# Row-wise squares for the second norm of a hybrid decoder block, and separate bank waits at the first gate and up products

### What does this kernel compute?

```python
D_MODEL = 1024; SEQ = 2048; D_FF = 2816; EPS = 1e-6

def rmsnorm(x, g):
    xf = x.astype(jnp.float32)
    y = xf * lax.rsqrt(jnp.mean(xf * xf, axis=-1, keepdims=True) + EPS)
    return (y * g.astype(jnp.float32)).astype(x.dtype)

def reference(x, ln1_g, w_in, lb_logits, hgrn_norm_g, attn_sinks, attn_norm_g, w_out, ln2_g, w_gate, w_up, w_down, final_g):
    ...
        u = rmsnorm(h, ln1_g[l])
        proj = u @ w_in[l]
        ...
        y_a = hgrn2_mixer(a_q, a_f, a_i, a_g, lower_bounds[l], hgrn_norm_g[l])
        y_b = swa_sink_attention(b_q, b_k, b_v, attn_sinks[l], attn_norm_g[l])
        h = h + jnp.concatenate([y_a, y_b], axis=-1) @ w_out[l]
        u = rmsnorm(h, ln2_g[l])          # the second norm
        h = h + (jax.nn.silu(u @ w_gate[l]) * (u @ w_up[l])) @ w_down[l]
    return rmsnorm(h, final_g)
```

### What does the change do?

The second norm's squares are no longer made chunk by chunk from the channel-major residual. After the residual of 128 tokens has been turned to token-major (`h_turn`), ScalarE squares that row tile and sums it along the row into one number per token (`hss`); this is one 128x1024 instruction in blocks 0 to 2, and two of 128x512 in the last, whose two sums VectorE adds. The root and the reciprocal are taken on 128x4; four small matmuls spread the reciprocals to all partitions in one bank, and ScalarE copies the bank to `factors`. GpSimd's sums, the matmul with ones, the root on 128x512 and the four reciprocals are gone. The steps are spread over slots 2 to 7 of the next block, or over column groups 2 to 7 of gate and up for the last block. In the first two column groups of gate and up, each of the three products that open a bank waits for the one residual add that reads that bank, where all waited for the eighth. The diff:

```diff
 KEY_PRODUCTS, V_TURN, KEYS, UPDATE, OUTPUT, NORM_SUM, NORM_MUL = 2, 3, 3, 4, 5, 6, 7
-H_SUM, H_TURN, H_ROOT, H_SCALE = 0, 2, 6, 10
+H_TURN, H_ROOT, H_SPREAD, H_FACTOR, H_SCALE = 2, 5, 6, 7, 10
 X_LOAD, X_STATS = 12, 24
...
         es = sb("es", [P, 2]); rs = sb("rs", [P, 2, 2]); den = sb("den", [P, 2]); rd = sb("rd", [P, 2])
+        hss, hsum, hln, rhln = (at(n, (P,) + shape, mix_at + 56 * K + 32 * i) for i, (n, shape) in enumerate(
+            (("hss", (TB, 2)), ("hsum", (TB,)), ("hln", (TB,)), ("rhln", (TB,)))))
...
         amask = tile("amask", 19, (P, TB, P))
         cuminv, gateq, ivT, key = (tile(n, 20 + i) for i, n in enumerate(("cuminv", "gateq", "ivT", "key")))
-        acc_main = tile("acc", 20)
+        hdump = at("hdump", (P, D), gu_at)
         forget = tile("forget", 27)
...
             return h_last if it == NSB - 1 else h_main
-        def acc_of(it):
-            return acc_last if it == NSB - 1 else acc_main
...
         s_xtr = sem("s_xtr")
         s_xT = sem("s_xT")
-        s_nsum = sem("s_nsum")
+        s_hss = sem("s_hss")
+        s_hsum = sem("s_hsum")
         s_root = sem("s_root")
         s_rroot = sem("s_rroot")
+        s_hmul = sem("s_hmul")
+        s_hfac = sem("s_hfac")
         s_xuhi = sem("s_xuhi")
...
         s_yalo = sem("s_yalo")
         s_h = sem("s_h")
-        s_hsq = sem("s_hsq")
-        s_hacc = sem("s_hacc")
...
                 eng.wait_ge(s_blk, 3 * (NG * p + NG - (n == 2)))
             elif p == 0:
-                eng.wait_ge((s_osa, s_osb)[n - 3], TB * NSB)
+                eng.wait_ge(*((s_hfac, NSB), (s_osb, TB * NSB))[n - 3])
             else:
...
                               start=True, stop=True)
                 last.then_inc(done, 1)
-            def sums_spread(bank, squares, done):
-                mm(bank[:, :], ones[:, :], squares, start=True, stop=True).then_inc(done, 1)
...
                 if i == 0:
                     pe.wait_ge(s_k, it * 4 + 4)
-                    if it:
-                        pe.wait_ge(s_root, it)
                 if b == 0:
...
                     pe.wait_ge(s_y1, it * HEADS + a)
                 elif it:
-                    pe.wait_ge(s_osa, it * TB)
+                    pe.wait_ge(s_hfac, it)
                 for b in range(TB):
...
                 last.then_inc(s_xtr, 1)
-            def h_sum(it, bank):
-                pe.wait_ge(s_hacc, it * KD + KD)
-                sums_spread(bank, acc_of(it)[:, :], s_nsum)
+            def h_spread(it):
+                pe.wait_ge(s_rroot, it + 1)
+                pe.wait_ge(s_osa, it * TB + TB)
+                spread(X[2], rhln, s_hmul)
             def h_turn(it, b):
+                if b == 0 and it == NSB - 1:
+                    pe.wait_ge(s_h, NSB * KD)
                 if b:
...
                         if a is not None:
                             step(it, a)
-                    if it and slot == H_SUM:
-                        h_sum(it - 1, X[0])
+                    if it and slot == H_SPREAD:
+                        h_spread(it - 1)
                     if it and 0 <= slot - H_TURN < TB:
...
                 if start and g < 2:
                     if p == 0:
-                        pe.wait_ge(s_h, NSB * KD)
+                        pe.wait_ge(s_h, (NSB - 1) * KD + ({A11: 1, A12: 2, S1: 3}, {A11: 4, A12: 8, S1: 5})[g][o])
                     else:
...
                     for o in range(PRODUCTS):
                         ffn_product(p, g, o)
-                    if p == 0 and g == 1:
-                        h_sum(NSB - 1, X[2])
+                        if p == 0 and g == 7 and o == A12:
+                            h_spread(NSB - 1)
                     if p == 0 and 2 <= g < 2 + TB:
-                        pe.wait_ge(s_root, NSB)
                         h_turn(NSB - 1, g - 2)
...
                     if p >= 2:
                         act.wait_ge(s_oacc, it * (PAIRS - 1) + p - 1)
+                    elif it:
+                        act.wait_ge(s_hss, it * TB)
                     A(sqs[min(p, 1)][:, :], oT[p][:, :], ACT.Square).then_inc(s_osq, 1)
...
                   X[0][:, :].rearrange("p (c t) -> p c t", c=4), ACT.Copy).then_inc(s_xT, 1)
-            def h_root(it, bank):
-                act.wait_ge(s_nsum, it + 1)
-                A(factors_of(it)[:, :], bank[:, :], ACT.Sqrt, scale=1.0 / D, bias=epst[:, 0:1]).then_inc(s_root, 1)
+            def h_square(it, b):
+                n = it * TB + b
+                act.wait_ge(s_osb, n + 1)
+                if it == NSB - 1:
+                    staging = stage[b % 2]
+                    if b == 0:
+                        act.wait_ge(s_xn, NSB * TB)
+                        act.wait_ge(s_root, it)
+                    for half in range(2):
+                        if 2 * b + half:
+                            act.wait_ge(s_hss, n + b + half)
+                        A(acc_last[:, :], staging[:, half * T:(half + 1) * T], ACT.Square,
+                          accum_out=hss[:, b, half:half + 1]).then_inc(s_hss, 1)
+                else:
+                    if n:
+                        act.wait_ge(s_hss, n)
+                    A(hdump[:, :], os_[b % 2][:, :], ACT.Square, accum_out=hss[:, b, 0:1]).then_inc(s_hss, 1)
+            def h_root(it):
+                if it == NSB - 1:
+                    act.wait_ge(s_hsum, 1)
+                else:
+                    act.wait_ge(s_hss, it * TB + TB)
+                if it:
+                    act.wait_ge(s_rroot, it)
+                A(hln[:, :], hsum[:, :] if it == NSB - 1 else hss[:, :, 0], ACT.Sqrt, scale=1.0 / D,
+                  bias=epst[:, 0:1]).then_inc(s_root, 1)
+            def h_factor(it):
+                act.wait_ge(s_hmul, it + 1)
+                A(factors_of(it)[:, :], X[2][:, :], ACT.Copy).then_inc(s_hfac, 1)
             def h_turn(it, b):
...
                 act.wait_ge(s_osb, it * TB + b + 1)
                 act.dma_start(ht_scr[it * TB + b, :, :], staging[:, :]).then_inc(s_out[b % 2], 16)
+                h_square(it, b)
             def slots(it):
...
                     if slot == SWA_MUL:
                         swa_hi(it, 0)
+                    if it and slot == H_FACTOR:
+                        h_factor(it - 1)
                     for begin, step in ((P_TURN, p_turn), (SCORE, scores), (PV, pv)):
...
                         if a is not None:
                             step(it, a)
-                    if it and slot == H_SUM:
-                        h_root(it - 1, X[0])
                     if it and 0 <= slot - H_TURN < TB:
                         h_turn(it - 1, slot - H_TURN)
+                    if it and slot == H_ROOT:
+                        h_root(it - 1)
                     if slot == X_STATS:
...
                         wait_unit_used(act, it, n)
                         make_hi(it, n)
-                def square(c):
-                    act.wait_ge(s_h, it * KD + c + 1)
-                    if c >= 2:
-                        act.wait_ge(s_hacc, it * KD + c - 1)
-                    A(sqs[c % 2][:, :], h_of(it)[:, c, :], ACT.Square).then_inc(s_hsq, 1)
                 unit(OUT_B + 1)
-                for c in range(4):
-                    square(c)
                 unit(OUT_B + 2)
                 if following:
...
                     roots(it + 1, 2, TB)
                     x_hi(it + 1, 0)
-                square(4)
                 unit(OUT_B + 3)
                 if following:
                     x_hi(it + 1, 1)
                 else:
                     op_hi(0, T2)
-                square(5)
                 unit(OUT_B + 4)
                 if following:
                     for b in range(2, TB):
                         x_hi(it + 1, b)
-                square(6)
                 if not following:
                     ffn_hi(0, 0)
                     op_hi(0, T1)
                     op_hi(0, T3)
                 unit(OUT_B + 5)
-                square(7)
...
                         if p == 0 and g == 0 and o == S2:
                             op_hi(0, T4)
-                        if p == 0 and g == 1 and o == A22:
-                            h_root(NSB - 1, X[2])
                         if p == 0 and 3 <= g < 3 + TB and o == S1:
                             h_turn(NSB - 1, g - 3)
+                        if p == 0 and g == 6 and o == S4:
+                            h_root(NSB - 1)
+                        if p == 0 and g == 7 and o == S1:
+                            h_factor(NSB - 1)
                         if g == NG - 1 and o == S3:
...
                     if a:
                         dve.wait_ge(s_key, n)
-                    elif it:
-                        dve.wait_ge(s_nsum, it)
                     V.reciprocal(cuminv[:, half], cum[w][:, half]).then_inc(s_inv, 1)
...
                     if it and 0 <= slot - H_TURN < TB:
                         h_turn(it - 1, slot - H_TURN)
-                    if it and 0 <= slot - H_ROOT < TB:
```

(46 more changed lines are left out.)

### What does the profiler show before the change?

How to read it: one execution, slowest core, us unless ns; L and a number is a source line. 1 busy time by engine, 2 the same in 40 slices (tenths; PEclk the granted TensorE clock), 3 DMA queues, 4 the chain that set the end, 5 groups by cost and what they waited for, 6 DMA issues and landing times.

```text
span 2333.5 us, 29887 instructions
## 1 busy us (share of the span) xinstructions
PE 2272.5 (97%) x11336; PEld 1886.6 (81%) x11336; DVE 1355.0 (58%) x2047; ACT 981.0 (42%) x1727; POOL 478.4 (21%) x376
## 2 busy tenths in 40 slices
PE   6999999999999999899999999999999999999998
PEld 5888788878887888678888888778888888888786
DVE  5775588557865786656554544753555555543444
ACT  4554545444544554443333333532433333332422
POOL 1230223122222122332222320000222223200000
PEclk9999999999999999999999999999999999999999
DMA  4222332233323323523232216646232222235463
GB/s 118 83 81 81 109 110 92 94 104 118 96 86 106 103 89 117 183 73 113 86 127 73 91 55 245 229 136 235 90 105 82 93 84 84 81 109 192 138 212 126
DMA packets 217854, 269.87 MB, mean 116 GB/s; under 512 B 12784, under 2 KB 164336, under 8 KB 214896
## 3 DMA queue, kind: packets, MB, share of 16 engines
q1 hardware_dynamic: 215408, 259.58, 33.8%
q10 hardware_dynamic: 2304, 8.39, 0.9%
HBM read 219.69 MB, written 48.23 MB: 115 GB/s over the span
## 4 chain that ended last, share of the span: by engine, by line
PE 81%; DVE 7%; issue 3%; ACT 3%; DMA 3%; POOL 1%; SPq 1%; ACTq 0%; DVEq 0%; POOLq 0%
PE M L1050 9%; PE M L1052 9%; PE M L1051 9%; PE M L758 7%; PE M L760 6%; PE M L759 6%; PE M L1080 3%; PE M L1082 3%; PE M L1081 3%; PE X L1081 3%; PE X L1080 3%; PE X L1082 3%; PE X L1050 3%; PE X L1052 3%; PE X L1051 2%
## 5 line engine op out<-in xcount | busy, mean ns | idle before, releaser
L1536 DVE TENSOR_TENSOR wlo<-raw,whi 128x1024 fp32r<-128x1024 f32 x120 | 161.8, 1348 | 216.9 <-ACT whi L1110 216.9
L758 PE MATMUL M<-uhi,whi 128*128 128x512 f32 x704 | 283.9, 403 | 1.7 <-DVE ulo L1558 1.5
L760 PE MATMUL M<-uhi,wlo 128*128 128x512 f32 x704 | 275.4, 391 | 0.0
L759 PE MATMUL M<-ulo,whi 128*128 128x512 f32 x704 | 274.8, 390 | 0.0
L1950 DVE TENSOR_TENSOR dw_lo<-dw_raw,dw_hi 128x1024 fp32r<-128x1024 f32 x88 | 108.0, 1228 | 263.2 <-ACT dw_hi L1443 262.9
L1050 PE MATMUL M<-t_hi,wu_hi 128*128 128x512 f32 x616 | 240.1, 390 | 1.6 <-DVE wu_lo L1871 0.9
L1052 PE MATMUL M<-t_hi,wu_lo 128*128 128x512 f32 x616 | 240.0, 390 | 0.0
L1051 PE MATMUL M<-t_lo,wu_hi 128*128 128x512 f32 x616 | 239.7, 389 | 0.0
L1443 ACT ACTIVATE dw_hi<-dw_raw 128x1024 fp32r<-128x1024 f32 x88 | 93.3, 1061 | 313.0 <-DMA dw_raw<-in_w_down_dram 309.8
L1871 DVE TENSOR_TENSOR wu_lo<-fraw,wu_hi 128x512 fp32r<-128x512 f32 x132 | 133.1, 1018 | 111.6 <-ACT wu_hi L1386 111.2
L1110 ACT ACTIVATE whi<-raw 128x1024 fp32r<-128x1024 f32 x120 | 126.6, 1055 | 156.4 <-PE M L760 140.2
(11 more groups left out here) (271 smaller groups left out, 5252.2 us busy)
## 6 DMA issues: line engine op xcount, KB each, us to landing
raw<-in_w_in_dram SPq DMA_DIRECT2D x88, 512.0 KB, 3.8
dw_raw<-in_w_down_dram SPq DMA_DIRECT2D x88, 512.0 KB, 3.7
fraw<-in_w_gate_dram SPq DMA_DIRECT2D x44, 512.0 KB, 4.6
fraw<-in_w_up_dram SPq DMA_DIRECT2D x44, 512.0 KB, 4.8
a_scr<-au SPq DMA_DIRECT2D x88, 256.0 KB, 2.0
da_raw<-a_scr SPq DMA_DIRECT2D x88, 256.0 KB, 3.9
raw<-in_w_out_dram SPq DMA_DIRECT2D x32, 512.0 KB, 3.8
xs<-in_x_dram SPq DMA_DIRECT2D x32, 256.0 KB, 4.1
```

The costliest lines, as they stand in the source:

```text
L758: mm(bank, whi[s][:, kb, :], hi, start=first, stop=False)
L759: mm(bank, whi[s][:, kb, :], lo, start=False, stop=False)
L760: return mm(bank, wlo[s][:, kb, :], hi, start=False, stop=last)
L1536: V.tensor_tensor(wlo[s][:, :, :], raw[s][:, :, :], whi[s][:, :, :].bitcast(F32), ALU.subtract).then_inc(s_lo[s], 1)
```

### How long did it take before?

| | |
|---|---|
| time, median of 3 runs | 2338.1 us (2337.46 to 2338.29) |
| the profiled execution | 2335.22 us, its span 2333.5 us |
| mean granted TensorE clock | 0.997 |
| TensorE matmul busy | 2272.5 us, 97% |
| VectorE busy | 1355.0 us, 58% |
| ScalarE busy | 981.0 us, 42% |
| GpSimd busy | 478.4 us, 21% |
| chain of waits | TensorE 81%, VectorE 7%, issue 3%, ScalarE 3%, DMA 3%, GpSimd 1% |

### Faster or slower?

The kernel needs nearly the same time, 0.28% more.

| | before | changed |
|---|---|---|
| median | 2337.2 us (10 runs, 2335.2 to 2340.3) | 2344.4 us (10 runs, 2340.5 to 2346.6) |
| ratio | | 1.0028, 95% interval 1.0018 to 1.0038 |
| profiled execution | 2335.2 us, span 2333.5 us | 2344.9 us, span 2343.1 us |

The account below looks back on a forecast made before the run. TensorE, busy 97% of the span, was taken as the bound. Terms: -6.7 at gate and up, -1.7 and -1.0 in slot 0, +0.5 for ScalarE's added work, about -9 us, giving 2329.2 us, range 2325.8 to 2334.0.

Parts of the forecast that it names:

- TensorE does not wait there: Slots 2 to 5: ScalarE, about half busy, has room for the added squares and table loads without making TensorE wait.
- I price this at 0.5 us: ScalarE's added squares, sum read, table loads and copy, less VectorE's saved reciprocals, were to cost 0.5 us in sum.
- its cost of 2.4 us: Start of gate and up: the first product's 12 matmuls run slowly after the 5.97 us wait, adding about 2.4 us.
- The strongest way to the other side: Slots 2 to 7: ScalarE's squares and table loads hold the attention chain, 7 us per block, about 2350 us; slower 0.03.
- give 6.7 us there: Start of gate and up: 6.0 us of wait and 2.4 us of slow start saved, 1.7 us of waiting kept.
- 1.7 us of waiting: Second product of gate and up: still waits for the last add and its own weight, near 981.4, about 1.7 us.
- The forecast gains of 2.7 us in slot 0: Three earlier blocks: GpSimd-sum wait gone, 1.7 us in all; low-part waits of 0.6 to 0.7 us each shrink, 1.0 us.

### Why was the prediction wrong?

The prediction was 2329.2 us, 8 us below the 2337.2 us of the kernel before; measured were 2344.4 us, 7 us above it. The main cause is one wait that the change creates. In each of the three blocks whose slots carry the norm of the block before, TensorE reaches the spreading product (the four small matmuls that bring the reciprocals to all partitions) before the reciprocal is made, and waits 4.6 us for it, 13.7 us in all; TensorE's clock falls to 1.2 GHz at each of these waits, and TensorE works at half clock for 3.4, 4.6 and 4.9 us. With the turns, squares and root merely one slot earlier, all the work kept, the kernel took 2325.7 us: the order is worth 18.7 us.

- **"TensorE does not wait there" and "I price this at 0.5 us."** This step failed. It priced ScalarE's squares, table loads and root in slots 2 to 5 and the copy behind them. It took ScalarE's and TensorE's idle time in the trace of the kernel before as room for the new work, and asked whether that work would hold up the old steps. It did not follow the new chain to its own consumer. In the changed kernel TensorE turns the last row tile of the residual at 301.6 to 302.7 us, and VectorE copies its second half only at 310.10 us: it lags behind TensorE by most of a slot, which is one group of 24 matmuls with the small steps behind it, some 8 us. That copy and the square, table load, root and reciprocal then need until 314.2 us, and TensorE was at the product at 309.7 us. The lengths could be had from rows of before, the square's from a like instruction; their place in time was not worked out. With the table load taken away, the wait was 3.3 us instead of 4.6: it is as long as what stands in the chain.
- **The half clock was counted where it would be saved and not where it would be made.** The prediction had read its cost of 2.4 us at the 5.97 us wait before the first gate product. At the new 4.6 us waits TensorE works at half clock for 3.4, 4.6 and 4.9 us, which by half of these times costs an estimated 1.7, 2.3 and 2.4 us. That the clock falls behind such gaps agrees with the Trainium skill, TensorE: Matmul & The Clock Gate, section "Why this matters for your kernels", which warns against idle gaps between bursts of matmuls.
- **The strongest way to the other side was half right.** It had ScalarE's work hold the attention chain on which TensorE waits, 7 us in each block. The size was near (5 to 6 us per block). The mechanism was not, as far as it laid the loss on the amount of work: with the same amount one slot earlier the blocks are 239.7 and 239.8 us long, as before the change (239.8 and 239.5 us). But ScalarE's lateness did hold TensorE at one more place: with the spreading product made free of its wait the kernel still took 2336.1 us, and TensorE then waited 7.7 us in three for ScalarE's copy that empties the bank of that product.
- **The bank waits were to let the first gate product start and give 6.7 us there.** The size was about right by luck, for the cause was wrong. With the bank waits alone the time did not move (2337.4 us, ratio 0.9997): the first product started 3.35 us earlier, and the second waited 3.49 us for its weight. With the new norm and the old single wait the time was that of both (2344.0 us). In the changed kernel the last add follows 0.3 us behind TensorE's last group instead of 5.1 us, as ScalarE's squares are gone: they waited for adds, and the conversions that VectorE needed stood behind them. That chain is read from the traces; no run took away the squares alone. The prediction had seen the squares hold back one weight's low part, but left the last add and the second product's weight near their old times and kept 1.7 us of waiting; none is left.
- **A gain that was not foreseen.** Before, ScalarE also waited 2.72 us for GpSimd's sums to free a buffer, and TensorE 2.6 us for the weight made behind it, at 963 us. Both are gone without the sums. In the run with the turns earlier, block 3 to the first gate matmul is 231.9 us instead of 239.0, and gate and up 426.7 instead of 428.1: 8.5 us gained.
- **The forecast gains of 2.7 us in slot 0 came, and did not shorten the blocks.** The wait for GpSimd's sum (1.7 us in all) went, and so did the three waits of 0.6 to 0.7 us for the turned input's low part, a line that only the kernel before has: `PE M L792 <- DVE ulo L1558: 1.9, 3, 0.7`. But with the turns earlier TensorE waited 3.7 us in three for VectorE to read the scores out of their bank, and 2.6 us in three for the copy of the factors, and the blocks are as long as before.

The balance by stages of the profiled runs, up to the end of gate and up: blocks 1, 2 and 3 of the changed kernel are 5.0, 5.6 and 5.7 us longer than in the run with the turns earlier, 16.3 us; that run in turn gains 7.1 us in the tail of block 3 and 1.4 us in gate and up against the kernel before. With a first block that ends 0.8 us earlier, this leaves the changed kernel 7.1 us behind the kernel before. Some 2.5 us more are lost behind that point, where the changed kernel has two half-clock stretches of 3.4 us in the down products. They stand behind waits of 1.97 and 1.81 us for VectorE. Such stretches are not in the down products of the kernel before, which have waits of up to 2.2 us, but came at varying places in four of the five other runs; why one such wait brings the clock down and another does not is open.

A table load took ScalarE 1.28 us in every trace, which is what the Trainium skill states under ScalarE: Activation LUTs, "What ACT_TABLE_LOAD costs". It adds a drain of about 1.38 us; here the root started 0.01 us behind the load, and taking the load away shortened the wait by 1.27 us, so in this queue the measured 1.28 us was the whole price.

### What carries over to other kernels?

Where one engine runs ahead of the others, a new step's consumer on that engine has to be placed by time and not by slot number: take the moment at which the last input is ready on the lagging engine, add the whole serial tail (copy, square, table load, root, reciprocal), and compare it with the moment at which the leading engine arrives. Starting the chain one slot earlier cost nothing here and was worth 18.7 us. An off-path engine's short step can matter through the queue behind it: squares that waited for adds delayed conversions, and these the very add that TensorE waited for; loosening the wait itself gave nothing while the squares were there (2337.4 us).

### What did the runs show of the hardware?

TensorE's clock fell to half behind waits much shorter than 4.6 us, but not behind each of them. In the seven profiled executions, start and end of the program left out, every stretch at half clock began inside a wait of TensorE or at most 1.3 us behind its end. By the length of the wait:

| wait of TensorE | waits | with half clock |
|---|---|---|
| 4.6 to 6.0 us | 7 | 7 |
| 3.3 to 3.5 us | 4 | 3 |
| 2.2 to 2.8 us | 9 | 4 |
| 1.7 to 2.0 us | 16 | 5 |
| 0.9 to 1.6 us | 34 | 0 |

Two of them: in the changed kernel a wait of 1.97 us was followed by matmuls of 0.63 us, and in the kernel before one of 2.63 us was not:

```profile
1542.17 0.47 PE L1081 MATMUL M<-dw_hi,da_hi 128*128 128x512 f32 x1 [1.97 <-DVE res L1995]
...
1543.52 0.63 PE L1083 MATMUL M<-dw_hi,da_lo 128*128 128x512 f32 x1
```

```profile
965.27 0.50 PE L758 MATMUL X<-yhi,whi 128*128 128x512 f32 x1 [2.63 <-DVE wlo L1536]
965.60 0.39 PE L759 MATMUL X<-ylo,whi 128*128 128x512 f32 x1
```

The stretches were 3.4 or 6.8 us long, and waits of the same length met both (4.57 us: 3.4 us; 4.59 us: 6.8 us). The longer ones cost less than twice as much, as about 2 us of them lay in the wait: TensorE worked at half clock for 3.4 us against 4.6 and 4.9 us, an estimated difference of 0.6 to 0.8 us of time, and the changed kernel's block 2 is 0.7 us longer than its block 1.
